# Two float32 transformer blocks on one core: in 24 pairs of feed-forward blocks, two chunks of the contraction are multiplied with Strassen's seven block products

## The chip, the cores and the metric

The kernel runs on one core of a Trainium2 chip. The metric is device time in microseconds (us), lower is better, as a median of several executions. The trace comes from one more execution, with the hardware profiler on.

## What is computed

The reference takes 256 tokens of width 2048 in float32 through two transformer blocks. What this change touches are the two feed-forward parts, one in each block, both with a hidden width of 5632:

```python
x = x + (jax.nn.silu(hf @ w_gate[layer]) * (hf @ w_up[layer])) @ w_down[layer]
```

`hf` is 256 x 2048 (normed tokens; the second block has the same line with its own weights), `w_gate` and `w_up` are 2048 x 5632, `w_down` is 5632 x 2048.

## The kernel before

**Tiling.** Every product is cut into blocks: 256 tokens by 512 output columns, kept in PSUM as 128 partitions x 1024 (two token tiles of 512 columns; `acc` has two such slots, which consecutive blocks use in turn). The contraction is cut into chunks of 128. Weights come from HBM as one stream of units; a unit is 128 x 1024 float32 (512 KB), that is two contraction chunks of one block's 512 columns. There are 844 units.

**Precision.** Each float32 value is split into a high part of type fp32r and the rest. ScalarE copies `raw` to `w_hi` (L913), VectorE subtracts to get `w_lo` (L1364), and TensorE adds up three products: w_hi·a_hi, w_hi·a_lo and w_lo·a_hi. A unit is therefore 2 chunks x 2 token tiles x 3 = 12 matmuls of 128 x 512 (L479): eight with `w_hi`, then four with `w_lo`.

**Order.** The engines run instruction lists in written order and meet at semaphores. `raw`, `w_hi` and `w_lo` are rings of four. ScalarE may write a slot of `w_hi` only when TensorE has done the unit that was there (`w_used`). In the feed-forward parts both ScalarE and VectorE stand four units ahead in their lists: at step i of a pair they split the unit i + 4, and that can begin when TensorE has done the unit i. SyncE reloads a slot of `raw` when VectorE has made its low part (`raw_read`).

**The feed-forward part** (`mlp`) has three groups of 3, 4 and 4 hidden blocks. For each hidden block p a *pair* of blocks is computed, gate and up, of 8 units each ("up pair"). ScalarE takes the gate block with a Silu (L1014, `gated`), VectorE multiplies it with the up block (L1419, `take_up`). During the next pair VectorE transposes the result with 16 instructions of 32 rows (L1499), ScalarE makes its high part (L1020, `hidden_hi`), VectorE its low part (L1461, `hidden_low`). After each group come four blocks, two pairs, of the down projection ("down pairs"), with 6 units per block in the first group and 8 in the others; VectorE adds each to x (L1413, `take_added`). After the third group the next norm is prepared as well.

## Time and profile before

| | us |
|---|---|
| median of 3 executions (2387.97 to 2388.83) | 2388.45 |
| the profiled execution | 2390.59 |
| its span, first to last instruction | 2388.8 |
| TensorE busy in the span | 2380.6 |
| VectorE busy in the span | 1727.6 |
| ScalarE busy in the span | 1145.1 |

Busy time is the time in which an engine has at least one instruction under way. TensorE's share says little by itself, since consecutive matmuls overlap in the records; the distance between their starts tells how fast it goes.

### The profile page before, as it was taken

How to read it: one execution, taken by the hardware profiler on the slowest of the kernel's cores; microseconds unless marked ns; L12 is line 12 of the kernel's file. 1: busy time of each engine (PE TensorE's matmuls, PEld its weight loads, DVE VectorE, ACT ScalarE, POOL GpSimd, SP SyncE). 2: the span in 40 equal slices, each digit the busy share in tenths (PEclk: the TensorE clock that was granted, in tenths of full speed). 3: DMA queues.
4: the chain of work that ended last, by engine and by line, in shares of the span. 5: the costliest groups of instructions: out<-in, count | busy, mean ns of one | idle time of the engine just before them, and what ended most of it. 6: DMA issues, size and time to landing. Idle time of an engine off the chain costs nothing.

```text
span 2388.8 us, 31593 instructions
## 1 busy us (share of the span) xinstructions
PE 2380.6 (100%) x10836; PEld 1983.8 (83%) x10836; DVE 1727.6 (72%) x2386; ACT 1145.1 (48%) x1561; POOL 12.8 (1%) x26
## 2 busy tenths in 40 slices
PE   9999999999999999999999999999999999999999
PEld 7988888888888888888888888888888888888887
DVE  7798887876567656668897977977656765666885
ACT  6554555644444434445554445454444443444553
POOL 1000000000000000000000000000000000000000
PEclk9999999999999999999999999999999999999999
DMA  8655555556565665556555564565655565565655
GB/s 294 240 176 185 167 168 175 187 188 207 189 198 178 208 194 189 198 177 196 187 191 200 180 213 161 193 202 187 208 188 199 178 209 193 189 197 180 206 191 168
DMA packets 126859, 461.97 MB, mean 193 GB/s; under 512 B 14096, under 2 KB 14736, under 8 KB 126112
## 3 DMA queue, kind: packets, MB, share of 16 engines
q1 hardware_dynamic: 123648, 446.49, 56.7%
q0 software_dynamic: 2816, 13.68, 1.7%
q8 instruction: 72, 1.18, 0.2%
q14 instruction: 35, 0.29, 0.0%
q10 hardware_dynamic: 288, 0.33, 0.0%
HBM read 458.35 MB, written 2.10 MB: 193 GB/s over the span
## 4 chain that ended last, share of the span: by engine, by line
PE 99%; ACT 0%; DMA 0%; DVE 0%; issue 0%; SPq 0%; DVEq 0%
PE acc L479 94%; PE acc L758 1%; PE acc L484 1%; PE po L741 1%; PE acc L672 1%; PE po L733 1%; PE pt L712 0%; PE acc L687 0%; PE acc L516 0%; PE pt L568 0%; DMA heads<-mem_in 0%; PE acc L657 0%; PE acc L694 0%; ACT tmp_a L1084 0%; PE po L516 0%; ACT tmp_b L1084 0%
## 5 line engine op out<-in xcount | busy, mean ns | idle before, releaser
L1364 DVE TENSOR_TENSOR w_lo<-raw,w_hi 128x1024 fp32r<-128x1024 f32 x844 | 1025.7, 1224 | 580.5 <-ACT w_hi L913 573.0
L913 ACT ACTIVATE w_hi<-raw 128x1024 fp32r<-128x1024 f32 x843 | 890.3, 1060 | 1028.7 <-PE acc L479 951.7
L479 PE MATMUL acc<-w_hi,norm_hi 128*128 128x512 f32 (+1 forms) x2228 | 867.2, 389 | 0.1
L479 PE MATMUL acc<-w_hi,norm_lo 128*128 128x512 f32 (+1 forms) x2228 | 864.0, 388 | 0.0
L479 PE MATMUL acc<-w_lo,norm_hi 128*128 128x512 f32 (+1 forms) x2228 | 592.7, 388 | 0.0
L479 PEld LDWEIGHTS acc<-w_hi,norm_hi 128*128 128x128 f32 x2228 | 418.3, 188 | 85.8 <-issue 0.8
L479 PEld LDWEIGHTS acc<-w_hi,norm_lo 128*128 128x128 f32 x2228 | 418.3, 188 | 85.0
L479 PEld LDWEIGHTS acc<-w_lo,norm_hi 128*128 128x128 f32 x2228 | 417.1, 188 | 85.8
L479 PE MATMUL acc<-w_hi,mix_hi 128*128 128x512 f32 x1088 | 424.7, 390 | 1.9 <-ACT w_hi L1162 1.9
L479 PE MATMUL acc<-w_hi,mix_lo 128*128 128x512 f32 x1088 | 423.8, 390 | 0.0
L479 PE MATMUL acc<-w_lo,mix_hi 128*128 128x512 f32 x1088 | 291.6, 390 | 0.0
L479 PEld LDWEIGHTS acc<-w_hi,mix_hi 128*128 128x128 f32 x1088 | 204.5, 188 | 44.7 <-ACT w_hi L1162 2.3
L479 PEld LDWEIGHTS acc<-w_lo,mix_hi 128*128 128x128 f32 x1088 | 204.8, 188 | 42.6
L479 PEld LDWEIGHTS acc<-w_hi,mix_lo 128*128 128x128 f32 x1088 | 204.5, 188 | 42.3
L1499 DVE STREAM_TRANSPOSE tmp_c<-tmp_b 32x256 f32<-32x256 f32 x352 | 153.3, 435 | 4.9
L1499 DVE STREAM_TRANSPOSE heads<-tmp_a 32x256 f32<-32x256 f32 x208 | 90.6, 435 | 3.1
L1499 DVE STREAM_TRANSPOSE tmp_c<-x 32x256 f32<-32x256 f32 x160 | 69.7, 436 | 2.6
L1413 DVE TENSOR_TENSOR x<-x,acc 128x1024 f32<-128x1024 f32 x36 | 43.9, 1219 | 7.2 <-PE acc L479 6.8
L1014 ACT ACTIVATE tmp_d<-acc,r_tok 128x512 f32<-128x512 f32 x44 | 27.9, 686 | 32.8 <-PE acc L479 32.8
L932 ACT ACTIVATE norm_hi<-tmp_c,vec 128x256 fp32r<-128x256 f32 x52 | 22.2, 498 | 35.4 <-DVE tmp_c L1499 35.4
L1020 ACT ACTIVATE mix_hi<-tmp_c 128x1024 f32 (+1 forms) x22 | 23.4, 1063 | 31.3 <-DVE tmp_c L1499 31.3
L1419 DVE SCALAR_TENSOR_TENSOR tmp_b<-acc,r_tok,tmp_d 128x512 f32<-128x512 f32 x44 | 31.0, 746 | 9.2 <-PE acc L479 9.2
(235 smaller groups left out, 912.9 us busy)
## 6 DMA issues: line engine op xcount, KB each, us to landing
raw<-stream SPq DMA_DIRECT2D x843, 512.0 KB, 4.2
heads<-x_in POOLq DMA_DIRECT2D x4, 512.0 KB, 9.2
x<-x_tok POOLq DMA_DIRECT2D x4, 512.0 KB, 7.4
x<-mem_tok POOLq DMA_DIRECT2D x2, 1024.0 KB, 6.9
x<-x_tok POOLq DMA_DIRECT2D x1, 2048.0 KB, 9.7
heads<-rows_in POOLq DMA_DIRECT2D x2, 1024.0 KB, 8.4
heads<-decay_in POOLq DMA_DIRECT2D x4, 512.0 KB, 5.2
heads<-mem_in SPq DMA_DIRECT2D x3, 512.0 KB, 7.4
```

Of the source, the lines that this page charges most:

```text
L479: last = pe.matmul(acc[:, slot, c * NB:c * NB + width], a[:, k * T + c * P:k * T + (c + 1) * P], w[:, s, kk * width:(kk + 1) * width], sta ...
L484: last = pe.matmul(acc[:, slot, c * T:(c + 1) * T], w[:, s, kk * NB + c * P:kk * NB + (c + 1) * P], a[:, k * T:(k + 1) * T], start=clear a ...
L672: last = pe.matmul(dst[:, at:at + width], src[:, q * T + t * P:q * T + (t + 1) * P], heads[:, k * T:k * T + width], start=t == 0 and i == ...
L733: last = pe.matmul(po[:, n % 2, t * width:(t + 1) * width], prob_t[:, kk * T + t * P:kk * T + (t + 1) * P], heads[:, v:v + width], start=t ...
L741: last = pe.matmul(po[:, n % 2, q0:T], heads[:, v:v + P], prob_t[:, kk * T + q0:(kk + 1) * T], start=kk == 0, stop=kk == TT - 1, skip_grou ...
L758: last = pe.matmul(acc[:, slot, c * T:(c + 1) * T], w[:, (first + ki) % RING, kk * NB + c * P:kk * NB + (c + 1) * P], a[:, k * T:(k + 1) * T],
L913: act.activation(w_hi[:, (units.fixed - 1) % RING, :], src, ACT.Copy).then_inc(w_hi_ready, 1)
L1014: last = act.activation(tile_of(tmp_d, t), tile_of(src, t), ACT.Silu, scale=r_col[:, t:t + 1])
L1364: dve.tensor_tensor(w_lo[:, s, :], src, w_hi[:, s, :].bitcast(F32), ALU.subtract)\
L1413: took(dve.tensor_tensor(x_of(b), x_of(b), by_tile(src), ALU.add))
L1419: last = dve.scalar_tensor_tensor(out=tile_of(dst, t), in0=tile_of(src, t), scalar=r_col[:, t:t + 1], in1=tile_of(other, t), op0=ALU.mult, ...
L1499: last = dve.transpose(to_rows[:, :, :, of * 32:(of + 1) * 32], rows[of * 32:(of + 1) * 32, :, :, to * 32:(to + 1) * 32])
```

## The change

In 12 pairs of each feed-forward part (9 up pairs and 3 down pairs), so 24 in all, the first unit of both blocks is taken out of the stream. These two units are a 2 x 2 arrangement of weight tiles of 128 x 512 (two contraction chunks, two blocks), and the activations that meet them are 2 x 2 tiles of 128 x 128 (two chunks, two token tiles). Before, these were eight tile products of three matmuls each. Now they are seven, in Strassen's form:

- GpSimd loads the four weight tiles with a DMA of 1 MB into `heads` when the pair before has been closed (`load_seven`). VectorE makes four sums of them (`seven_sums`). ScalarE makes the high parts of the seven operands in two copies of 4 and 3 tiles (`seven_hi`, parts 0 and 1), VectorE the low parts (`seven_lo`). The sums of activations are made twice for each feed-forward part and once more for each group that has such down pairs (`sums_raw`, `sums_hi`, `sums_lo`).
- **Opening**: late in the pair before, TensorE computes four of the seven products into the pair's four banks (`open_seven`, 12 matmuls).
- **Joining**: ScalarE copies the first bank out (`first_out`), VectorE combines the banks with four operations (`combine`), ScalarE writes one bank back (`third_in`).
- **Closing**: at the start of the pair, TensorE waits for these and adds the other three products (`close_seven`, 9 matmuls). Then both blocks go on with their remaining units, 7 instead of 8 (5 instead of 6 in the first group's down pair).

Since a pair's banks are written while the pair before is still in use, the pairs alternate between `acc` and the banks of `pt` and `po`, which the attention parts use. The loops of `mlp` are written out. The core of the diff (tables, GpSimd, TensorE, ScalarE, VectorE):

```diff
+SEVEN = [(g, "up", p) for g in range(len(GROUPS)) for p in range(0 if g else 2, GROUPS[g])]
+SEVEN += [(g, "down", p) for g in range(LAST_GROUP) for p in range(0 if g else 1, 2)]
+SEVEN.sort(key=lambda pair: (pair[0], pair[1] == "down", pair[2]))
+N_SEVEN = len(SEVEN)
...
+SEVEN_CUTS = ((0, 5), (5, 7))
...
+            def load_seven(j):
+                pool.dma_start(heads[:, L_TILE * T:L_TILE * T + 8 * NB].rearrange("p (a n) -> p a n", a=2)[:, :, 0:2 * NB],
+                               seven_in[j].rearrange("p (a n) -> p a n", a=2)).then_inc(seven_landed, 16)
+
+            for j in range(N_SEVEN):
+                if j:
+                    pool.wait_ge(seven_used, j)
+                else:
+                    pool.wait_ge(w_used, U_MLP_AT[0] + 2)
+                load_seven(j)
...
+            def products(j, terms, act, ready, clear):
+
+                sums = sums_at(j // N_SEVEN, hidden_sums(j))
+                pe.wait_ge(*ready)
+                for bank, of, tile in terms:
+                    if of[0] == "a":
+                        k, t = int(of[1]) - 1, int(of[2]) - 1
+                        at = slice(k * T + t * P, k * T + (t + 1) * P)
+                        a_hi, a_lo = act[0][:, at], act[1][:, at]
+                    else:
+                        at = (int(of[1]) - 1) * P
+                        a_hi, a_lo = (heads_r[:, (sums + i) * T + at:(sums + i) * T + at + P] for i in (0, 2))
+                    for i, (w, a) in enumerate(((hi7, a_hi), (hi7, a_lo), (lo7, a_hi))):
+                        last = pe.matmul(bank, a, w(tile), start=clear and i == 0, stop=i == 2, skip_group_check=True)
+                return last
+
+            def open_seven(j, act, ready):
+
+                c11, c12, c21, c22 = quarters_of(j)
+                pe.wait_ge(block_taken, first_of(j) - 2)
+                pe.wait_ge(seven_ready, 2 * j + 1)
+                pe.wait_ge(act_ready, sums_needed(j))
+                products(j, ((c11, "a11", W11), (c22, "s1", T1), (c12, "s2", T2), (c21, "s3", T3)), act, ready, True)\
+                    .then_inc(products_done, 1)
+
+            def close_seven(j, act, ready):
+
+                c11, c12, c21, c22 = quarters_of(j)
+                pe.wait_ge(seven_ready, 2 * j + 2)
+                pe.wait_ge(combined, j + 1)
+                pe.wait_ge(third_copied, j + 1)
+                products(j, ((c11, "a21", W21), (c12, "s4", W22), (c21, "a22", T4)), act, ready, False)\
+                    .then_inc(seven_used, 1)
...
+                    for p in range(n):
+                        pair = g, "up", p
+                        j = seventh(which, pair)
+                        if p == 1:
+                            base = operands.fixed
+                            hidden_ready[g] = operand_ready, base + 1
+                        if (g, p) == (0, 0):
+                            operands.add(len(cuts) - 1)
+                            two_in_parts(NU, norm, cuts, need)
+                        elif j is None:
+                            one_block(NU, norm, token_major=True)
+                            one_block(NU, norm, token_major=True, mid=opening(pair, 3))
+                        else:
+                            close_seven(j, norm, norm_ready)
+                            one_block(NU - 1, norm, k0=UK, token_major=True, opened=True)
+                            one_block(NU - 1, norm, k0=UK, token_major=True, opened=True,
+                                      mid=opening(pair, 2))
+                        operands.add(int(p > 0))
...
+                        else:
+                            after = lambda ki: down(ki + 1)
+                            close_seven(j, mix, hidden_ready[g])
+                            for i, (at, end) in enumerate(SEVEN_CUTS if p == 0 else ((0, nd - 1),)):
+                                for back in (1, 0):
+                                    one_block(nd - 1, mix, k0=UK, token_major=True, need=after, part=range(at, end),
+                                              back=back * (i > 0), opened=True,
+                                              mid=opening(pair, 4 if p == 0 else 2) if not i + back else None)
...
+            def seven_hi(j, part):
+
+                first, n = ((W11, 4), (W22, 3))[part]
+                if part == 0:
+                    act.wait_ge(seven_summed, j + 1)
+                act.activation(hi7(first, n), raw7(first, n), ACT.Copy).then_inc(seven_hi_ready, 1)
...
+            def first_out(j):
+
+                act.wait_ge(products_done, j + 1)
+                act.activation(u_first, quarters_of(j)[0], ACT.Copy).then_inc(first_copied, 1)
+
+            def third_in(j):
+
+                act.wait_ge(third_summed, j + 1)
+                act.activation(quarters_of(j)[2], u_third, ACT.Copy).then_inc(third_copied, 1)
...
+                def preparing(j, at):
+
+                    if j is None:
+                        return {}
+                    return {at: [lambda: seven_hi(j, 0)], at + 1: [lambda: seven_hi(j, 1)]}
+
+                def joining(j, at):
+
+                    if j is None:
+                        return {}
+                    return {at: [lambda: first_out(j)], at + 1: [lambda: third_in(j)]}
...
+                        if j is None:
+                            sums = {5: [lambda: sums_hi(which, False)], NU - 1: [gated]}
+                            steps(2 * NU, both(early, sums, preparing(after, 6), joining(after, 13)))
+                        else:
+                            sums = {10: [lambda: sums_hi(which, True)]} if p == 2 and g < LAST_GROUP else {}
+                            if after is None and g < LAST_GROUP:
+                                after_ = seventh(which, (g, "down", 1))
+                                ready_ = {}
+                            else:
+                                after_, ready_ = after, joining(after, 11)
+                            steps(2 * NU - 2, both(early, preparing(after_, 5), {NU - 2: [gated]}, sums, ready_))
...
+                            steps(2 * nd, both(turned_, joining(after, 9)))
+                        else:
+                            steps(2 * nd - 2, both(turned_, preparing(after, 6 if p == 0 else 5),
+                                                   joining(after, 2 * nd - 5 if nd > 6 else 9)))
...
+            def seven_sums(j):
+
+                dve.wait_ge(seven_landed, 16 * (j + 1))
+                dve.tensor_tensor(raw7(T3), raw7(W22), raw7(T1), ALU.subtract)
+                link(dve.tensor_tensor(raw7(T1), raw7(T1), raw7(W11), ALU.subtract))
+                link(dve.tensor_tensor(raw7(T2), raw7(W22), raw7(T1), ALU.subtract))
+                dve.tensor_tensor(raw7(T4), raw7(W21), raw7(T2), ALU.subtract).then_inc(seven_summed, 1)
+
+            def seven_lo(j, part):
+
+                first, n = ((W11, 4), (W22, 3))[part]
+                dve.wait_ge(seven_hi_ready, 2 * j + part + 1)
+                dve.tensor_tensor(lo7(first, n), raw7(first, n), hi7(first, n).bitcast(F32), ALU.subtract)\
+                    .then_inc(seven_ready, 1)
...
+            def sums_raw(which, hidden, used):
+
+                dve.wait_ge(seven_used, used)
+                src_hi, src_lo = (mix_hi, mix_lo) if hidden else (norm_hi, norm_lo)
+                at = sums_at(which, hidden) + 2
+                s1, s2, s3, s4 = (heads[:, at * T + i * P:at * T + (i + 1) * P] for i in range(4))
+                a11, a21, a12, a22 = (u_third[:, i * P:(i + 1) * P] for i in range(4))
+                link(dve.tensor_tensor(u_third, chunks(src_hi, 0, 2).bitcast(F32), chunks(src_lo, 0, 2).bitcast(F32), ALU.add))
+                link(dve.tensor_tensor(s1, a21, a22, ALU.add))
+                link(dve.tensor_tensor(s2, s1, a11, ALU.subtract))
+                dve.tensor_tensor(s3, a11, a21, ALU.subtract)
+                dve.tensor_tensor(s4, a12, s2, ALU.subtract).then_inc(act_summed, 1)
...
+            def combine(j):
+
+                c11, c12, c21, c22 = quarters_of(j)
+                dve.wait_ge(first_copied, j + 1)
+                link(dve.tensor_tensor(u_second, u_first, c12, ALU.add))
+                dve.tensor_tensor(u_third, u_second, c21, ALU.add).then_inc(third_summed, 1)
+                dve.tensor_tensor(c12, u_second, c22, ALU.add)
+                dve.wait_ge(third_summed, j + 1)
+                dve.tensor_tensor(c22, u_third, c22, ALU.add).then_inc(combined, 1)
...
+                def preparing(j, at):
+
+                    if j is None:
+                        return {}
+                    return {at: [lambda: seven_sums(j)], at + 3: [lambda: seven_lo(j, 0)],
+                            at + 4: [lambda: seven_lo(j, 1)]}
+
+                def joining(j, at):
+
+                    return {} if j is None else {at: [lambda: combine(j)]}
...
+                        early = {1: [lambda: turning(range(2))], 2: [lambda: turning(range(2, 4), True)],
+                                 5: [lambda: hidden_low(p - 1, tmp_c[:, :])]} if p else {}
+                        if j is None:
+                            sums = {3: [lambda: sums_raw(which, False, which * N_SEVEN)],
+                                    6: [lambda: sums_lo(which, False)], NU - 1: [gated], 2 * NU - 1: [take_up]}
+                            steps(2 * NU, both(early, preparing(after, 5), joining(after, 13), sums))
+                        else:
+                            sums, used = {}, which * N_SEVEN + (SEVEN.index((g, "up", 2)) if g < LAST_GROUP else 0)
+                            if p == 2 and g < LAST_GROUP:
+                                sums = {9: [lambda: sums_raw(which, True, used)], 11: [lambda: sums_lo(which, True)]}
+                            ready_ = joining(after, 12)
+                            if after is None and g < LAST_GROUP:
+                                after = seventh(which, (g, "down", 1))
+                            ends_ = {NU - 2: [lambda: gated(NU - 1)], 2 * NU - 3: [lambda: take_up(NU - 1)]}
+                            steps(2 * NU - 2, both(early, preparing(after, 4), sums, ready_, ends_))
+                    if g == LAST_GROUP:
+                        break
+                    for p in range(2):
+                        pair = g, "down", p
+                        j, after = (seventh(which, q) for q in all_pairs[all_pairs.index(pair):][:2])
+                        first, k = 2 * p, nd - 1
+                        if j is None:
+                            early = {i: [lambda i=i: turning((i,), i == 3)] for i in range(4)}
+                            ends_ = {5: [lambda: hidden_low(n - 1, tmp_c[:, :])],
+                                     9: [lambda: take_added(2 * nd - 2, 0)], 11: [lambda: take_added(2, 1)]}
+                            steps(2 * nd, both(early, ends_, joining(after, 10)))
+                            continue
+                        if p == 0:
+                            early = {0: [lambda: turning(range(2))], 1: [lambda: turning(range(2, 4), True)],
+                                     4: [lambda: hidden_low(n - 1, tmp_c[:, :])]}
+                            ends_ = {2 * k - 3: [lambda: take_added(2 * k - 2, first)],
+                                     2 * k - 1: [lambda: take_added(2, first + 1)]}
+                            ready_ = both(preparing(after, 5), joining(after, 2 * k - 2))
+                        else:
+                            early = {}
+                            ends_ = {k - 1: [lambda: take_added(k, first)], 2 * k - 1: [lambda: take_added(k, first + 1)]}
+                            ready_ = both(preparing(after, 4), joining(after, 2 * k - 2 if k > 5 else 9))
+                        steps(2 * k, both(early, ready_, ends_))
```

**VectorE, an up pair.** Before, in the loop body of `mlp`, from the second half of the transposes to `hidden_low` (REGISTER_ALU and ISA rows step counters):

```order
L1499 STREAM_TRANSPOSE tmp_c<-tmp_b 32x2x4x32 x8
L1362 REGISTER_ALU
L1364 TENSOR_TENSOR w_lo<-raw,w_hi 128x1024 [waits w_hi_ready]
L1362 REGISTER_ALU
L1364 TENSOR_TENSOR w_lo<-raw,w_hi 128x1024 [waits w_hi_ready]
L1362 REGISTER_ALU
L1364 TENSOR_TENSOR w_lo<-raw,w_hi 128x1024 [waits w_hi_ready]
L1460 REGISTER_ALU
L1461 ISA [waits hi_ready]
L1461 TENSOR_TENSOR mix_lo<-tmp_c,mix_hi 128x1024
```

The same place in the changed kernel, in the second group's second up pair, where L1598 is the low part of a unit, L1695 `hidden_low`, L1810 to L1813 `seven_sums` and L1819 `seven_lo`:

```order
L1733 STREAM_TRANSPOSE tmp_c<-tmp_b 32x2x4x32 x8
L1598 TENSOR_TENSOR w_lo<-raw,w_hi 128x1024 [waits w_hi_ready] x2
L1810 TENSOR_TENSOR heads<-heads 128x512 [waits seven_landed]
L1811 TENSOR_TENSOR heads<-heads 128x512
L1812 TENSOR_TENSOR heads<-heads 128x512 [waits dve_done]
L1813 TENSOR_TENSOR heads<-heads 128x512 [waits dve_done]
L1598 TENSOR_TENSOR w_lo<-raw,w_hi 128x1024 [waits w_hi_ready]
L1695 TENSOR_TENSOR mix_lo<-tmp_c,mix_hi 128x1024 [waits hi_ready]
L1598 TENSOR_TENSOR w_lo<-raw,w_hi 128x1024 [waits w_hi_ready] x2
L1819 TENSOR_TENSOR heads_r<-heads,heads_r 128x2048 [waits seven_hi_ready]
```

The four sums came in between the low parts of steps 4 and 5, and the tiles' first low part behind that of step 7.

**ScalarE, the same pair.** Before, up to `gated` (of three high parts of units between `hidden_hi` and it, the last):

```order
L912 REGISTER_ALU [waits raw_landed2]
L913 ACTIVATE w_hi<-raw 128x1024 [waits w_used]
L1009 ISA
L1010 REGISTER_ALU [waits block_taken]
L1014 ACTIVATE tmp_d<-acc,r_tok 128x512 [waits w_used]
L1014 ACTIVATE tmp_d<-acc,r_tok 128x512
```

Now, where L1249 is `hidden_hi`, L1090 the high part of a unit, L1187 `seven_hi` and L1243 `gated`:

```order
L1249 ACTIVATE mix_hi<-tmp_c 128x1024 [waits hidden_turned]
L1090 ACTIVATE w_hi<-raw 128x1024 [waits w_used,raw_landed0]
L1187 ACTIVATE heads_r<-heads 128x2048 [waits seven_summed]
L1090 ACTIVATE w_hi<-raw 128x1024 [waits w_used,raw_landed1]
L1187 ACTIVATE heads_r<-heads 128x1536
L1243 ACTIVATE tmp_d<-pt,r_tok 128x512 [waits w_used,block_taken]
L1243 ACTIVATE tmp_d<-pt,r_tok 128x512
L1090 ACTIVATE w_hi<-raw 128x1024 [waits w_used,raw_landed2]
```

Between the high parts of steps 5 and 7 now stand a wait for VectorE's sums, two large copies and the Silu.

**VectorE, the down pair of the first group.** Before, between the blocks added to x there were six low parts:

```order
L1413 TENSOR_TENSOR x<-x,acc 128x2x512 [waits w_used]
L1364 TENSOR_TENSOR w_lo<-raw,w_hi 128x1024 [waits w_hi_ready,block_taken]
L1364 TENSOR_TENSOR w_lo<-raw,w_hi 128x1024 [waits w_hi_ready] x5
L1413 TENSOR_TENSOR x<-x,acc 128x2x512 [waits w_used]
L1364 TENSOR_TENSOR w_lo<-raw,w_hi 128x1024 [waits w_hi_ready,block_taken]
```

Now (L1647 is `take_added`, L1846 to L1850 `combine`), from step 5 to the pair's end:

```order
L1647 TENSOR_TENSOR x<-x,pt 128x2x512 [waits w_used]
L1598 TENSOR_TENSOR w_lo<-raw,w_hi 128x1024 [waits w_hi_ready,block_taken]
L1598 TENSOR_TENSOR w_lo<-raw,w_hi 128x1024 [waits w_hi_ready] x2
L1819 TENSOR_TENSOR heads_r<-heads,heads_r 128x2048 [waits seven_hi_ready]
L1598 TENSOR_TENSOR w_lo<-raw,w_hi 128x1024 [waits w_hi_ready]
L1819 TENSOR_TENSOR heads_r<-heads,heads_r 128x1536 [waits seven_hi_ready]
L1598 TENSOR_TENSOR w_lo<-raw,w_hi 128x1024 [waits w_hi_ready]
L1846 TENSOR_TENSOR tmp_a<-tmp_a,acc 128x512 [waits first_copied]
L1847 TENSOR_TENSOR heads<-tmp_a,acc 128x512 [waits dve_done]
L1848 TENSOR_TENSOR acc<-tmp_a,acc 128x512
L1850 TENSOR_TENSOR acc<-heads,acc 128x512 [waits third_summed]
L1647 TENSOR_TENSOR x<-x,po 128x2x512 [waits w_used]
```

The joining of the next pair stands behind step 9 of this pair's 10.

## Rows read from the trace of the kernel before

**Rows 1.** The page: busy time of each engine, and TensorE's waits

```profile
PE 2380.6 (100%) x10836; PEld 1983.8 (83%) x10836; DVE 1727.6 (72%) x2386; ACT 1145.1 (48%) x1561; POOL 12.8 (1%) x26
PEclk9999999999999999999999999999999999999999
...
PE acc L479 <- ACT w_hi L1162: 1.9, 1, 1.9
```

**Rows 2.** The chain that ended last: start, us, what, instructions

```profile
428.11 731.72 PE acc L479 x3228
...
1454.20 922.09 PE acc L479 x4068
```

**Rows 3.** Timeline of TensorE and ScalarE, one up pair: start, us

```profile
675.50 0.39 PE L479 MATMUL acc<-w_hi,norm_hi 128*128 128x512 f32 x1
675.70 1.06 ACT L913 ACTIVATE w_hi<-raw 128x1024 fp32r<-128x1024 f32 x1 [1.60 <-PE acc L479]
...
686.49 1.06 ACT L1020 ACTIVATE mix_hi<-tmp_c 128x1024 f32 x1 [1.58 <-DVE tmp_c L1499]
...
687.46 1.05 ACT L913 ACTIVATE w_hi<-raw 128x1024 fp32r<-128x1024 f32 x1
...
694.74 1.27 ACT L1014 ACTIVATE tmp_d<-acc,r_tok 128x512 f32<-128x512 f32 x2 [1.66 <-PE acc L479]
...
695.89 1.06 ACT L913 ACTIVATE w_hi<-raw 128x1024 fp32r<-128x1024 f32 x1
```

**Rows 4.** Timeline of VectorE in the same pair

```profile
676.79 1.23 DVE L1364 TENSOR_TENSOR w_lo<-raw,w_hi 128x1024 fp32r<-128x1024 f32 x1 [1.07 <-ACT w_hi L913]
677.93 3.57 DVE L1499 STREAM_TRANSPOSE tmp_c<-tmp_b 32x256 f32<-32x256 f32 x8
681.51 1.23 DVE L1364 TENSOR_TENSOR w_lo<-raw,w_hi 128x1024 fp32r<-128x1024 f32 x1
682.77 3.60 DVE L1499 STREAM_TRANSPOSE tmp_c<-tmp_b 32x256 f32<-32x256 f32 x8
686.40 3.50 DVE L1364 TENSOR_TENSOR w_lo<-raw,w_hi 128x1024 fp32r<-128x1024 f32 x3
689.81 1.22 DVE L1461 TENSOR_TENSOR mix_lo<-tmp_c,mix_hi 128x1024 f32 x1
```

**Rows 5.** Timeline of VectorE, operations of 512 and 1024 columns

```profile
1182.52 0.68 DVE L1485 TENSOR_TENSOR tmp_b<-tmp_c,heads 128x512 f32<-128x512 f32 x1
1183.12 0.69 DVE L1486 TENSOR_TENSOR tmp_b<-tmp_c,heads 128x512 f32<-128x512 f32 x1
1183.84 1.23 DVE L1488 TENSOR_TENSOR tmp_a<-tmp_a,tmp_b 128x1024 f32<-128x1024 f32 x1
```

**Rows 6.** Groups by line and shape: busy us, mean ns | idle before

```profile
L1485 DVE TENSOR_TENSOR tmp_b<-acc,tab 128x512 f32<-128x512 f32 x9 | 6.1, 681 | 0.0
L1103 ACT ACTIVATE tmp_c<-pt 128x512 f32<-128x512 f32 x16 | 8.8, 589 | 1.6 <-PE pt L712 1.5
L1333 ACT ACTIVATE tmp_b<-tmp_a 128x1024 f32<-128x1024 f32 x3 | 3.2, 1062 | 0.7 <-DVE tmp_a L2113 0.6
L1337 ACT ACTIVATE tmp_b<-tmp_a 128x256 f32<-128x256 f32 x2 | 0.8, 416 | 3.0 <-DVE tmp_a L2137 3.0
```

**Rows 7.** DMA issues: count, KB each, median us to landing

```profile
raw<-stream SPq DMA_DIRECT2D x843, 512.0 KB, 4.2
heads<-rows_in POOLq DMA_DIRECT2D x2, 1024.0 KB, 8.4
```

**Rows 8.** Start of the run: timeline of TensorE, then a window with PEclk

```profile
8.40 0.55 PE L479 MATMUL acc<-w_hi,mix_hi 128*128 128x512 f32 x1 [1.93 <-ACT w_hi L1162]
...
9.18 0.63 PE L479 MATMUL acc<-w_hi,mix_hi 128*128 128x512 f32 x1
9.61 0.63 PE L479 MATMUL acc<-w_hi,mix_lo 128*128 128x512 f32 x1
...
9.00:12.00 3.00, 3.00 (x8) 2.33 (x8) 2.63 (x4) 2.24 (x4) 1.22 (x2) 0.50 1.02 395
```

More of the change, by code:

```diff
@@ L888, in _ @@
         def _(act):
[L889 to L890 removed]
+            raws, units, taken, rows, turned, hidden, squared_turns, finals, norms, kept_, scales, sums_made = (
+                Tally() for _ in range(12))
             job = [0]
@@ L1342, in _ @@
         def _(dve):
-            raws, units, ends, taken, his, squared, sums, roots_n, funcs, rows, own, evicted, roped, moved = (
-                Tally() for _ in range(14))
+            raws, units, ends, taken, his, squared, sums, roots_n, funcs, rows, own, evicted, roped, moved, sums_made = (
+                Tally() for _ in range(15))
             def link(ins):
```

397 lines of the change are left out of this document (239 added, 158 removed).

## The prediction, made before the changed kernel ran

> **What bounds the kernel now.** I read the page first: TensorE is busy for 2380.6 of 2388.8 us, VectorE for 72% and ScalarE for 48%, and its granted clock stands at nine tenths or more in all 40 slices, the higher of its two levels, 2.4 GHz [rows 1]. The list of TensorE's waits holds nothing in the feed-forward parts; its longest wait, 1.9 us, is at the start of the run [rows 1]. The chain in order of time then gives the price of a matmul: two stretches without a gap, 731.72 us for 3228 and 922.09 us for 4068 matmuls of 128 x 512, both 0.2267 us each [rows 2]. A unit of 12 takes 2.72 us. Both feed-forward parts lie inside these stretches, so TensorE alone sets their time, and it has no idle time that a new wait could hide in.
>
> Third, the timelines of one up pair, for how far the other engines run ahead. TensorE starts a unit at 675.50, ScalarE starts the high part that waited for this 0.20 later and takes 1.06, VectorE starts the low part at 676.79, that is 1.29 after TensorE [rows 3, 4]. That part belongs to a unit TensorE wants only 3 units, 8.16 us, later. These engines can be about 7 us late with ordinary units before TensorE notices.
>
> **What is removed.** Seven products instead of eight, three matmuls each, in 24 pairs: 72 matmuls x 0.2267 = 16.3 us [rows 2]. The matmuls that stay have the old shape and a weight load each, as before; I take the same price. DMA traffic does not change: 48 units of 512 KB become 24 loads of 1 MB. VectorE loses 48 low parts.
>
> **What is added, and where TensorE waits for it.** No ring of four covers the new waits. The opening needs the low part of the first four tiles (`seven_ready`), the closing needs `combined`. So I walk the lists. E(i) is the time at which TensorE has done unit i of a pair, from the start of the closing, if it never waits: 9 closing matmuls are 2.04, so E(i) = 2.04 + 2.72 i; the opening of the next pair is asked for at E(10) = 29.24 and takes 2.72. Units 11 to 14 and the next closing follow, E(14) = 42.84.
>
> Durations: VectorE's distance between starts is 1.14 for a low part, 3.58 and 3.63 for eight transposes, 1.26 from the second low part to its transposes [rows 4]; for 512 columns 0.60, or 0.72 where the next waits for the result; duration 0.69 [rows 5]. From 0.69 at 512 and 1.23 at 1024 columns it rises by 1.05 per 1000, so the operation of 2048 columns, which the trace does not have, takes 2.30, between one of 1024 (1.23) and two (2.46) [rows 5]. ScalarE: 0.416 at 256 and 1.062 at 1024 columns [rows 6] give 1.92 at 2048 and 1.49 at 1536, between 1.06 and 2.12; the next starts 0.09 before an end (686.49 to 687.46) and 1.15 after the start of the two Silus [rows 3]. From a VectorE end to a ScalarE or TensorE start I take 0.12: the transposes end at 686.37, ScalarE starts at 686.49 [rows 3, 4]. The Trainium skill (VectorE: DVE Perf Modes, "The TRN2 errata — SBUF-src ops pay a fixed extra latency per instruction") gives (N+151)/0.96 ns for a float32 tensor_tensor, 2.29 us at 2048 columns; by it the sum would be 0.2 lower.
>
> *Up pair with transposes, next pair opened in it* (p of 1, 2 and 3 in the second group, 1 and 2 in the third, 10 in all). VectorE: low part 1 at E(1) + 1.29 = 6.05, transposes 7.19, low part 2 at 10.77, transposes 12.03, low parts 3 and 4 at 15.66 and 16.80, the four sums from 17.94, done at 20.69 (0.60 + 0.72 + 0.73 + 0.69). ScalarE has stood at `seven_summed` since about 17.8. Behind it in its list are: the copy of four tiles from 20.81, high part 6 from 22.64, the copy of three tiles from 23.61, the Silus from 25.01, high part 7 from 26.16 to 27.22. VectorE, meanwhile, does low part 5 and `hidden_low`, waits for 6 and then for 7, starts that at 27.25, and `seven_lo` of four tiles at 28.39, done at 30.69. TensorE sees it at 30.81 and asked at 29.24: it waits 1.57. Times 10: **15.7**.
>
> *The down pair of the first group* (2). It has only ten units: the opening is asked for at E(8) = 23.80. No transposes: low part 4 starts at E(4) + 1.29 = 14.21, sums from 15.35 to 18.10, `take_added` to 19.23, low parts 5 and 6. ScalarE: 18.22 copy, 20.05 high part 6, 21.02 copy, 22.42 high part 7 to 23.48. Low part 7 at 23.51, `seven_lo` 24.65 to 26.95: TensorE waits 3.27. Its opening and units 9 and 10 then run: E(9) = 32.51, E(10) = 35.23. Low part 9 at 33.80, `combine` at 34.94. Its four operations, 0.68 each in PSUM [rows 6], take 0.72 + 0.60 + 0.60 + 0.68 = 2.60, to 37.54. The closing is asked for at E(10) and waits 2.43 more. Times 2: **11.4**.
>
> *The other openings.* The first down pair of the second group (2): transposes end at 12.3 there, low part 8 stands at 26.23, `seven_lo` ends at 29.67: wait 0.55, **1.1**. The normal pair ahead of the first such up pair (2) has 12 units before the opening at 32.64, but also the sums of the activations (1.95) in front: `seven_lo` ends at 32.84, wait 0.32, **0.6**. In the pairs with p = 0 (4) and the second down pair of the second group (2) there are no transposes: `seven_lo` ends at about 28.1 and 26.8, before 29.24, nothing. The first down pair of the first group prepares nothing: nothing.
>
> *The other closings* (22). In the pairs of 14 units `combine` stands behind low part 12: done at E(12) + 1.29 + 1.14 + 2.60 + 0.12 = 5.15 against 5.44. `third_in` (about 0.6, [rows 6]) ends before. Nothing, but the cover is 0.3, and 0.05 to 0.1 in the two kinds of down pair where `take_added` stands just ahead. If an operation with a PSUM output costs 0.2 more than one with a PSUM input, four of them put 0.5 on each, 11 in all; I take 0 and keep 3 for the range.
>
> *The loads.* `load_seven` starts when the pair before is closed, at 2.04, and is wanted at 17.94 or 15.35. A load of 1 MB on GpSimd's queue landed in 8.4 [rows 7]: 5 or more of cover, nothing. Beside it the stream (4.2 a unit, [rows 7]) may double its landing; a slot of `raw` is wanted about 8 after it comes free, and TensorE's own lead of 7 lies behind that.
>
> Sum: -16.3 + 15.7 + 11.4 + 1.1 + 0.6 = +12.5. On the profiled execution's 2390.6 (span 2388.8) that is 2403.1; that one lies 2.1 over the median, so I predict 2388.45 + 12.5 = **2401.0**.
>
> **The bounds.** With ScalarE's and VectorE's large operations at their upper ends (2.12, 1.59, 2.46 in place of 1.92, 1.49, 2.30) each late opening costs 0.46 more: 16 of them 7, so 2408. With the closings' 3 it is 2411. At their lower ends (1.06, 1.06, 1.23) rival A holds, 2379; not quite halfway there, with the chain 1.0 shorter, the ten up pairs cost 5.7, the down pairs of the first group 9.4 and the other openings nothing: -1.2, 2387.
>
> **Rivals.**
> *A, the waits stay hidden and the kernel is faster.* The place is the opening: if the large operations cost little more than 128 x 1024 (1.06 and 1.23), the chain from `seven_summed` to `seven_ready` is 0.86 + 0.43 + 1.07 = 2.36 shorter, the 10 up pairs wait for nothing and the down pairs of the first group for 0.9 + 2.4: -16.3 + 6.7 = -9.6, 2379. It decides from where the chain is 1.0 shorter (10 x 1.0 + 2 x 1.0 + 1.7 = 13.7 against 12.5). For it: the engines have 28% and 52% of idle time. Against it: every row of two sizes shows a cost that grows with the columns [rows 5, 6].
> *B, the granted clock falls.* At the start of the run TensorE stood for 1.93 before 8.40, and then the clock was 0.50, the level of 1.2 GHz, for the window 9 to 12, where matmuls started 0.43 apart instead of 0.23 [rows 8]. Eight of those cost 1.6. If the two waits of 3.27 and the two of 2.43 do this, +6.4: 2407; if the 10 of 1.57 do too, +16 more: 2423. Against it: around these waits TensorE is fully busy, while at 8.40 it had only four matmuls of 512 columns and then the gap behind it. The Trainium skill (TensorE: Matmul & The Clock Gate, "Loop structure matters more than you think") says that a wait of TensorE for data between bursts can put the clock back to its lower level; by that rule the first of these two numbers holds.
> *C, the loads are late.* If 1 MB beside the stream took 17 instead of 8.4, it would land at 19.0: the sums with transposes ahead move by 1.1 (10 times) and those wanted at 15.35 by 3.7 (2 in the first group; in the six openings that waited for nothing 2.5 or 1.3 of it reach TensorE): 11 + 7 + 13 = 31, 2432. Only [rows 7] speaks on it, and against.
> *D, no measurable change*: A's mechanism halfway, as above, 2384 to 2393.
>
> **How the numbers follow.** Forecast 0.60 (2393 to 2412); A 0.13; B 0.09; C 0.03; D 0.15. The range leaves out A, the upper half of B, and C, 0.2 in all: 2386 to 2414. About 0.2% (4.8) is what a measurement can tell from no change: slower by over that, above 2393.2, 0.72; within it 0.15; faster 0.13.
>
> **What would show it.** Right: in TensorE's waits, the opening matmuls (`open_seven`) waiting for VectorE's L1819, ten times about 1.6 and twice about 3.3, and the closing in the first group's down pair about 2.4, twice for `combine`; ScalarE waiting for `seven_summed` about 3 in each of the ten; all else in the feed-forward parts at 0.2267 per matmul, 72 matmuls fewer (10764). Wrong: openings without waits (A), PEclk below nine tenths in slices of the feed-forward parts (B), VectorE waiting for the DMA at L1810 (C), closings of 14-unit pairs that wait. I would be wrong above all if the length of the copies (L1187) or of L1819 is far from 1.92 and 2.30.

## The result, and the profile after

The changed kernel takes 2403.63 us (median of 4 executions, 2403.2 to 2407.3); the kernel before took 2388.64 beside it (2387.97 to 2389.14). The ratio is 1.0066, 95% interval 1.0049 to 1.0084: 15.0 us slower. The forecast was 2401.0, with 2386 to 2414 as range.

The page of the changed kernel, busy time of each engine and the granted clock by slices:

```profile
PE 2371.4 (99%) x10764; PEld 1970.5 (82%) x10764; DVE 1888.3 (79%) x2614; ACT 1189.5 (50%) x1615; POOL 29.7 (1%) x50
...
PEclk9999999999999999999999999999999999999999
```

Against [rows 1] there are 72 matmuls fewer, as the change says, and VectorE has 161 us more. The span is 2401.9. The clock looks untouched, but a slice is 60 us long; what lasts 3 us doesn't show in it.

TensorE's waits in the whole run (line waited for: us in total, times, longest), in a list that had nothing in the feed-forward parts before:

```profile
PE acc L734 <- issue: 13.6, 8, 3.0
PE pt L734 <- issue: 5.6, 6, 1.3
PE acc L734 <- DVE acc L1850: 4.6, 2, 2.3
```

L734 is the matmul of the seven products. The first two lines are 14 openings (ten waits of 1.27, two of 2.97 and two of 0.25), the last is two closings, which wait for `combine`. "Issue" says that the profile has no releaser for an opening, so the releaser has to be read from the other engines. One up pair, TensorE first (start, duration, idle time before), then ScalarE, then VectorE:

```profile
707.18 1.07 PE L586 MATMUL po<-w_lo,norm_hi 128*128 128x512 f32 x4
709.51 0.47 PE L734 MATMUL acc<-heads_r,norm_hi 128*128 128x512 f32 x1 [1.27 <-issue]
709.82 0.39 PE L734 MATMUL acc<-heads_r,norm_lo 128*128 128x512 f32 x1
```

```profile
699.61 1.92 ACT L1187 ACTIVATE heads_r<-heads 128x2048 fp32r<-128x2048 f32 x1 [3.04 <-DVE heads L1813]
701.43 1.04 ACT L1090 ACTIVATE w_hi<-raw 128x1024 fp32r<-128x1024 f32 x1
702.38 1.47 ACT L1187 ACTIVATE heads_r<-heads 128x1536 fp32r<-128x1536 f32 x1
703.75 1.25 ACT L1243 ACTIVATE tmp_d<-pt,r_tok 128x512 f32<-128x512 f32 x2
704.89 2.95 ACT L1090 ACTIVATE w_hi<-raw 128x1024 fp32r<-128x1024 f32 x3
```

```profile
702.50 1.23 DVE L1598 TENSOR_TENSOR w_lo<-raw,w_hi 128x1024 fp32r<-128x1024 f32 x1 [0.66 <-ACT w_hi L1090]
705.98 1.23 DVE L1598 TENSOR_TENSOR w_lo<-raw,w_hi 128x1024 fp32r<-128x1024 f32 x1 [2.25 <-ACT w_hi L1090]
707.12 2.29 DVE L1819 TENSOR_TENSOR heads_r<-heads,heads_r 128x2048 fp32r<-128x2048 f32 x1
```

Read backwards: the opening starts 0.10 after `seven_lo` (L1819) ends at 709.41. That stands behind low part 7 (705.98), for which VectorE idled 2.25, because ScalarE's high part 7 (704.89) stands behind two copies and the Silus. ScalarE itself had idled 3.04 for the four sums. So two engines idle in the 10 us in which TensorE's wait comes about. The last four matmuls of the unit before start at 707.18, 0.227 apart, so TensorE asked at 708.09 and waited 1.42.

The chain that ended last (start us, us, what) around the first group's down pair, and the second feed-forward part's opening of the same kind:

```profile
620.58 2.97 issue
623.55 4.58 PE acc L734 x12
628.13 2.77 PE po L586 x12
...
635.13 0.70 DVE acc L1850
635.83 0.09 issue
635.92 2.29 PE acc L734 x9
...
708.25 1.27 issue
709.51 3.00 PE acc L734 x12
...
1763.16 2.97 issue
1766.13 4.37 PE acc L734 x12
```

Twelve matmuls take 4.58 and 4.37 behind the gaps of 2.97, but 3.00 behind one of 1.27. (The chain counts to the end of the last matmul. From the first start to the start of the next unit it is 4.4, 4.2 and 2.8.) Windows around the first of them (the number behind the five engines is the granted clock):

```profile
622.00:624.00 2.00, 0.45 (x2) 0.44 (x3) 2.00 (x2) 0.00 (x0) 0.00 (x0) 0.99 0.79 207
624.00:626.00 2.00, 2.00 (x7) 1.51 (x6) 2.00 (x2) 0.00 (x0) 0.00 (x0) 0.50 0.42 143
626.00:628.00 2.00, 2.00 (x8) 1.58 (x7) 0.25 (x1) 0.00 (x0) 0.00 (x0) 0.66 0.63 223
628.00:630.00 2.00, 2.00 (x10) 1.66 (x9) 0.00 (x0) 0.00 (x0) 0.00 (x0) 1.00 0.00 0
```

TensorE idled, started again, and then had the lower level of its clock for some 3 us. Such a stretch is called a fall of the clock from here on. Behind the two closings (2.32) and the ten gaps of 1.27 the clock stayed at 1.00 in this execution.

Last, the groups that the forecast had to estimate (busy us, mean ns of one):

```profile
L1819 DVE TENSOR_TENSOR heads_r<-heads,heads_r 128x2048 fp32r<-128x2048 f32 x24 | 54.8, 2284 | 0.0
L1187 ACT ACTIVATE heads_r<-heads 128x2048 fp32r<-128x2048 f32 x24 | 46.1, 1920 | 57.7 <-DVE heads L1813 57.7
L1187 ACT ACTIVATE heads_r<-heads 128x1536 fp32r<-128x1536 f32 x24 | 35.3, 1473 | 0.0
L1846 DVE TENSOR_TENSOR tmp_a<-tmp_a,acc 128x512 f32<-128x512 f32 x10 | 6.8, 680 | 0.0
L1850 DVE TENSOR_TENSOR acc<-heads,acc 128x512 f32<-128x512 f32 x10 | 6.9, 689 | 0.0
```

### The profile page after: what moved, and what is told of

Same layout as the page of the kernel before. It is cut to its first block, busy times and chain, and to the rows that moved or that the text cites. A ratio compares the mean times of both kernels' runs of the same rounds, so it can differ in the third digit from the quotient of the medians.

```text
span 2401.9 us, 30801 instructions
## 1 busy us (share of the span) xinstructions
PE 2371.4 (99%) x10764; PEld 1970.5 (82%) x10764; DVE 1888.3 (79%) x2614; ACT 1189.5 (50%) x1615; POOL 29.7 (1%) x50
## 4 chain that ended last, share of the span: by engine, by line
PE 98%; issue 1%; DVE 0%; ACT 0%; DMA 0%; SPq 0%; ACTq 0%; DVEq 0%
PE acc L586 67%; PE pt L586 11%; PE po L586 10%; PE acc L734 2%; PE pt L734 2%; PE po L734 1%; PE acc L935 1%; PE acc L591 1%; PE po L918 1%; PE acc L849 1%; PE po L910 1%; PE pt L889 0%; PE acc L864 0%; PE acc L623 0%; PE pt L675 0%
## 5 line engine op out<-in xcount | busy, mean ns | idle before, releaser
L1598 DVE TENSOR_TENSOR w_lo<-raw,w_hi 128x1024 fp32r<-128x1024 f32 x796 | 965.7, 1223 | 441.8 <-ACT w_hi L1090 435.3
L1090 ACT ACTIVATE w_hi<-raw 128x1024 fp32r<-128x1024 f32 x795 | 833.4, 1058 | 893.0 <-PE acc L586 573.2
L586 PE MATMUL acc<-w_hi,norm_hi 128*128 128x512 f32 (+1 forms) x1524 | 593.4, 390 | 0.1
L586 PE MATMUL acc<-w_hi,norm_lo 128*128 128x512 f32 (+1 forms) x1524 | 590.2, 388 | 0.0
L586 PE MATMUL acc<-w_lo,norm_hi 128*128 128x512 f32 (+1 forms) x1524 | 404.5, 387 | 0.0
L586 PEld LDWEIGHTS acc<-w_hi,norm_hi 128*128 128x128 f32 x1524 | 286.1, 188 | 58.3 <-issue 0.8
L586 PEld LDWEIGHTS acc<-w_hi,norm_lo 128*128 128x128 f32 x1524 | 286.2, 188 | 57.6
L586 PEld LDWEIGHTS acc<-w_lo,norm_hi 128*128 128x128 f32 x1524 | 285.0, 188 | 58.3
L1187 ACT ACTIVATE heads_r<-heads 128x2048 fp32r<-128x2048 f32 (+1 forms) x48 | 81.4, 1696 | 57.7 <-DVE heads L1813 57.7
L586 PE MATMUL pt<-w_hi,norm_hi 128*128 128x512 f32 x280 | 108.9, 389 | 0.0
L586 PE MATMUL pt<-w_hi,norm_lo 128*128 128x512 f32 x280 | 108.9, 389 | 0.0
L586 PE MATMUL po<-w_hi,norm_hi 128*128 128x512 f32 x280 | 108.9, 389 | 0.0
L586 PE MATMUL po<-w_hi,norm_lo 128*128 128x512 f32 x280 | 108.9, 389 | 0.0
L1819 DVE TENSOR_TENSOR heads_r<-heads,heads_r 128x2048 fp32r<-128x2048 f32 (+1 forms) x48 | 96.9, 2018 | 0.0
```

Of the source, the lines that this page charges most:

```text
L586: last = pe.matmul(out_[:, c * NB:c * NB + width], a[:, k * T + c * P:k * T + (c + 1) * P], w[:, s, kk * width:(kk + 1) * width], start=cl ...
L1090: act.activation(w_hi[:, (units.fixed - 1) % RING, :], src, ACT.Copy).then_inc(w_hi_ready, 1)
L1187: act.activation(hi7(first, n), raw7(first, n), ACT.Copy).then_inc(seven_hi_ready, 1)
L1598: dve.tensor_tensor(w_lo[:, s, :], src, w_hi[:, s, :].bitcast(F32), ALU.subtract)\
L1819: dve.tensor_tensor(lo7(first, n), raw7(first, n), hi7(first, n).bitcast(F32), ALU.subtract)\
```

## The experiments

Two theories were tested. *Order*: each wait comes from where a step stands in a list, so moving it one or two places takes the wait away, and the 16.3 us of the removed matmuls are then free to be had. *Work*: VectorE and ScalarE have too much to do in front of an opening, and the wait moves to another place. Beside these, what a wait does to the clock. The diffs are against the changed kernel, cut to the lines that matter; the kernel before ran beside each, with medians of 2387.95 to 2388.16.

**1. `seven_lo` before low part 7** (up pairs; `low` is 3 in the changed kernel):

```diff
-                    return {at: [lambda: seven_sums(j)], at + 3: [lambda: seven_lo(j, 0)],
+                    return {at: [lambda: seven_sums(j)], at + low: [lambda: seven_lo(j, 0)],
...
-                            steps(2 * NU - 2, both(early, preparing(after, 4), sums, ready_, ends_))
+                            steps(2 * NU - 2, both(early, preparing(after, 4, low=2), sums, ready_, ends_))
```

> Against the changed kernel, one step of VectorE's list moves: in the up pairs seven_lo of the first four tiles stands behind low part 6 of the pair, no longer behind low part 7. Theory 1 (the wait of an opening comes from the order of the list: seven_lo stood behind low part 7, which waited for ScalarE's high part 7, which stood behind two copies and the Silus): high part 6 ends 23.7 after the start of the closing, low part 6 24.9, seven_lo 27.1, before TensorE asks at 29.2. The ten gaps of 1.27 go, and so does the small one of 0.25 in no case (it is in a down pair). The time falls by 10 x 1.42 and 10 x 0.08, 15.0, to 2388.6; the down pairs of the first group keep their gaps of 2.97 and 2.32. Theory 2 (the two engines have too much work in front of the opening, whatever the order): low part 7 is now late in its turn, unit 11 waits where the opening did, and the time stays between 2401 and 2406.

Measured: 2388.93 (10 executions, 2384.66 to 2391.51), ratio 1.0001 (0.9992 to 1.0011). All ten gaps of 1.27 are gone. VectorE does the same work in another order and idles no more in front of low part 7:

```profile
702.47 1.23 DVE L1598 TENSOR_TENSOR w_lo<-raw,w_hi 128x1024 fp32r<-128x1024 f32 x1 [0.66 <-ACT w_hi L1090]
703.61 2.28 DVE L1819 TENSOR_TENSOR heads_r<-heads,heads_r 128x2048 fp32r<-128x2048 f32 x1
705.94 2.36 DVE L1598 TENSOR_TENSOR w_lo<-raw,w_hi 128x1024 fp32r<-128x1024 f32 x2
```

*Order* holds: even the slowest execution lies 9 under the 2401 that *work* needed. That the median meets its text to 0.3 is partly luck, since the executions spread over 6.9 us (those of the kernel before over 1.8 to 2.6). Their mean granted clocks sort them. The two at 2384.7 and 2384.9 had a mean clock of 1.000; those at 2386.4, 2386.6 and 2388.2 had 0.999; the five from 2389.7 to 2391.5 had 0.997. The profiled one is that of 2389.67, with three falls, behind both gaps of 2.97 and one of the two of 2.32. Three falls at about 1.6 (experiment 4) taken off it give 2384.9 as an estimate, which is where the two fastest lie. So in those two no fall came, though nothing had been done to the gaps of 2.97.

**2. The Silus behind high part 7** (ScalarE's list alone):

```diff
-                            steps(2 * NU - 2, both(early, preparing(after_, 5), {NU - 2: [gated]}, sums, ready_))
+                            steps(2 * NU - 2, both(early, preparing(after_, 5), {NU - 1: [gated]}, sums, ready_))
```

> Against the changed kernel one step of ScalarE's list moves: in the up pairs the two Silus stand behind high part 7 of the pair, no longer ahead of it; VectorE's list is that of the changed kernel. By the walk high part 7, low part 7 and seven_lo come earlier by the two Silus, 1.14 from start to start, so the gaps of 1.27 shrink to 0.13, and the 1.42 of each to about 0.3: 10 x 1.1 = 11 less, 2392.5. If ScalarE's Silus were not in the chain that the opening waits for, nothing changes, 2403.6.

Measured: 2392.82 (10 executions, 2390.24 to 2394.11), ratio 1.0018 (1.0009 to 1.0028): 10.8 less than the changed kernel. The ten gaps are 0.12 long. The chain runs over ScalarE's list, as the walk had it.

**3. The first group's down pair** (VectorE; ScalarE's two copies and its part of the joining stand one step earlier likewise):

```diff
-                            ready_ = both(preparing(after, 4), joining(after, 2 * k - 2 if k > 5 else 9))
+                            ready_ = both(preparing(after, 4 if g else 3), joining(after, 2 * k - 2 if k > 5 else 8))
```

> Against the changed kernel only the second down pair of the first group is altered: VectorE's four sums stand behind low part 3 (were 4) and seven_lo behind low parts 6 and 7 (were 7 and 8), the combining behind low part 8 (was 9), ScalarE's steps one earlier too. By the walk seven_lo ends at about 23.1 of 23.8 and the combining at about 30 of 31.9, so both gaps of each such pair go. Theory 1 (the granted clock falls because of the opening's long wait): with the wait the fall goes too, 2 x (3.1 + 2.5) and another 3.0 for the matmuls at the lower level, 14.2 in all, to 2389.4. Theory 2 (the clock falls there for another reason, e.g. it would fall at this place of the run anyway): 11.2, to 2392.4, and a PEclk of about 0.5 is still seen near 624. Theory 3 (too much work, the gap moves to the next unit): no more than 3 us less than 2403.6.

Measured: 2389.94 (10 executions, 2388.92 to 2391.72), ratio 1.0007 (0.9998 to 1.0017), 13.7 less. The closings' gaps are gone, those of the openings shrank from 2.97 to 0.25, and the twelve matmuls behind them take 3.00 in the chain, as behind 1.27:

```profile
620.71 0.25 issue
620.96 3.00 PE acc L734 x12
623.96 5.44 PE po L586 x24
```

No fall is left in the profiled execution. So the clock fell because of the wait and not because of the place.

**4. Longer and shorter gaps.** `seven_lo` one low part later (`low=4`), two later (`low=5`), and one later with half of the Silus behind high part 8:

```diff
-{NU - 2: [gated]}
+{NU - 2: [lambda: gated(range(1))], NU: [lambda: gated(range(1, TT))]}
```

> Against the changed kernel, seven_lo in the up pairs stands one low part later on VectorE (behind low part 8 in place of 7), so each of the ten gaps of 1.27 grows by one low part, 1.14, to about 2.4; the openings that waited for nothing (4 pairs without transposes) come near it, with up to 0.1 to 0.5 each. Theory 1 (the granted clock falls only from waits of about 3 us, as the gaps of 2.97 did and those of 2.32 did not): 10 x 1.14 + 1 = +12.4, 2416. Theory 2 (the fall depends on what came before it, not on the length of the gap): with gaps of 2.4 it falls in some of the ten, 1.5 to 1.7 more each, 2418 to 2432.

> Against the changed kernel, seven_lo in the up pairs stands two low parts later on VectorE (behind low part 9), so the ten gaps of 1.27 become 3.54. Theory 1 (from about 3 us on every gap drops the granted clock, as all gaps of 2.97 did): the ten gaps cost 10 x 2.28, and each of the ten openings behind them takes 1.5 longer (4.3 in place of 2.8): 2403.6 + 22.8 + 15 + 1 for the pairs without transposes = 2442. Theory 2 (the fall is a matter of chance at any length, 6 of 10 as with gaps of 2.40): 2436.

> Against the run with seven_lo one low part later (gaps of 2.40, 6 of 10 with a clock fall), the second of the two Silus in an up pair stands behind high part 8, so the ten gaps are shorter by 0.57: 1.83. Theory 1 (the chance of a fall rises with the length of the gap, none of 20 at 1.27, 6 of 10 at 2.40, 6 of 6 at 2.97): between 0 and 4 falls at 1.83; 2426.9 - 5.7 - (2 to 6) x 1.5 = 2412 to 2418. Theory 2 (above some 1.3 the length doesn't matter): about 6 falls of 10 again, 2421.

Measured: 2426.86 (4 executions, 2423.71 to 2428.5), 2457.66 (2455.91 to 2458.82) and 2413.17 (2410.63 to 2419.1). The first is 11 over the 2416 that its text had for the longer gaps alone. Two gaps of the same length in it, one without a fall and one with:

```profile
712.99 0.47 PE L734 MATMUL acc<-heads_r,norm_hi 128*128 128x512 f32 x1 [2.40 <-issue]
713.29 0.40 PE L734 MATMUL acc<-heads_r,norm_lo 128*128 128x512 f32 x1
...
713.76 2.21 PE L734 MATMUL acc<-heads_r 128*128 128x512 f32 x9
...
758.49 0.47 PE L734 MATMUL pt<-heads_r,norm_hi 128*128 128x512 f32 x1 [2.40 <-issue]
758.80 0.40 PE L734 MATMUL pt<-heads_r,norm_lo 128*128 128x512 f32 x1
...
759.26 2.43 PE L734 MATMUL po<-heads_r 128*128 128x512 f32 x6
761.49 1.48 PE L734 MATMUL pt<-heads_r 128*128 128x512 f32 x3
```

Six matmuls of the second take longer than nine of the first. Counted over the profiled executions of all kernels with such gaps, one execution of each (a fall: the twelve matmuls take 4.0 to 5.3 in place of 2.8, from the first start to the next unit's):

| idle time before an opening, us | gaps | falls of the clock |
|---|---|---|
| 1.27 | 20 | 0 |
| 1.83 | 10 | 2 |
| 2.00 | 4 | 3 |
| 2.40 | 10 | 6 |
| 2.97 | 12 | 12 |
| 3.54 | 10 | 10 |

A fall cost 1.2 to 1.6 us, in three of them 2.4. So length counts, as theory 1 of the third text had it, but there is no sharp edge: between 1.8 and 2.4 it is a matter of chance. The same kernel can also have another count in its next execution. With gaps of 1.83 the profiled execution took 2412.15, at a mean clock of 0.997, and another took 2419.1, at 0.994. And the 12 of 12 at 2.97 are no certainty, by the two fastest executions of experiment 1. The second text was too low by 16 us: I had given the 4 pairs without transposes 1 us in all, and they got gaps of 2.00, with 3 falls (4 x 2.15 + 3 x 1.5 = 13). With these, and 10 x 2.28 + 10 x 1.6 for the others, the sum is 2456. This explains the spread of experiment 1 as well: two gaps of 2.97 and two of 2.32 were left in it, and none to four of them drop the clock. Four falls at 1.6 are 6.4 of the 6.9; the two gaps of 2.32 alone could give no more than half of that.

**5. Both repairs** (1 and 3), then **6. all four places**: the same with `low=2` in the normal pair ahead, in the second group's first down pair and in the first group's second (the third change, which holds the repair of experiment 3 too):

```diff
-                            steps(2 * NU, both(early, preparing(after, 5), joining(after, 13), sums))
+                            steps(2 * NU, both(early, preparing(after, 5, low=2), joining(after, 13), sums))
...
-                            ready_ = both(preparing(after, 5), joining(after, 2 * k - 2))
+                            ready_ = both(preparing(after, 5, low=2), joining(after, 2 * k - 2))
...
-                            ready_ = both(preparing(after, 4), joining(after, 2 * k - 2 if k > 5 else 9))
+                            ready_ = both(preparing(after, 4 if g else 3, low=3 if g else 2), joining(after, 2 * k - 2 if k > 5 else 8))
```

> Both of the alterations before this one together. If the forecast's sum was right in its first term, 72 matmuls x 0.2267 = 16.3, and all waits but 2 x 0.4 and 2 x 0.13 are gone, the time is 2388.6 - 16.3 + 1.1 = 2373.4, ratio to the kernel before 0.994. Rival: the two repairs compete for the same idle time of VectorE or shift the later pairs, and less than 29 us comes back; a time above 2378 would say so. Second rival: a matmul of the changed kernel costs more than 0.2267 (10764 of them; 0.0003 each would be 3 us), seen as more busy time with no gap.

> Both repairs as in the run that joined them, and seven_lo one low part earlier in three more kinds of pair: the normal pair ahead of the first one by seven products, the first down pair of the second group, the second down pair of the first. There are no gaps of 0.25 left (4) and no late opening in the normal pair (2): 4 x 0.5 + 2 x 0.13 = 2.3 less than 2374.6, 2372.3. That would be the kernel before less 72 matmuls of 0.2267, within 0.5. If instead the openings' matmuls are dearer than others (the one at 0.31), the gain is under 1.

Measured: 2374.55 (5 executions), ratio 0.9942 (0.9929 to 0.9956), then 2371.97 (5 executions, 2371.36 to 2373.9), ratio 0.9930 (0.9916 to 0.9944). The first is 1.2 over its text, since two gaps of 0.25 were left in the repaired pairs, where the walk had none; each costs 0.5 with the dearer first matmul behind it. The last is 16.0 faster than the kernel before, and 31.7 faster than the changed one. Its list of TensorE's waits is as empty in the feed-forward parts as before the change, and its chain has the repaired pair in bare units:

```profile
614.07 8.16 PE po L586 x36
622.23 2.72 PE acc L734 x12
624.95 5.44 PE po L586 x24
630.39 2.04 PE acc L734 x9
```

Its feed-forward stretches run from 427.70 to 1151.28 and from 1445.65 to 2359.61, 723.58 and 913.96, against 731.72 and 922.09 [rows 2]: 16.3 less in sum. The products with Strassen's form have the price of all others, and *work* as a theory has fallen: nothing was taken off VectorE or ScalarE.

**7. The late joining alone**, put back into the fastest kernel:

> Against the fastest kernel so far (all four lists repaired, 2372.0) only the combining in the second down pair of the first group is put back to where the changed kernel has it, behind low part 9 on VectorE and high part 9 on ScalarE. Theory 1 (the closing's wait is its own, by the order of the list: low part 9 starts 1.29 behind unit 9 and is followed by 2.60 of combining, whatever the opening did): the two gaps of 2.32 are back, 2 x 2.45 = 4.9, 2376.9, plus up to 1 for each that drops the clock. Theory 2 (in the changed kernel the closing was late because the opening ahead of it had been late): no gap, 2372. On the clock: 2 of 12 gaps of 2.32 behind a late opening dropped it, against 6 of 10 of nearly the same length (2.40) in up pairs; if it is the late opening 12 us earlier that spares the closing, both gaps here drop the clock and the closings' nine matmuls take 3.1 in place of 2.1.

Measured: 2378.61 (5 executions, 2378.0 to 2380.99), ratio 0.9960 (0.9946 to 0.9975), 6.6 over experiment 6. Both gaps of 2.32 are back, without any late opening ahead: the closing's wait is its own.

```profile
622.51 2.72 PE acc L734 x12
...
632.20 0.70 DVE acc L1850
632.90 0.09 issue
632.99 3.88 PE acc L734 x9
```

This one of the two dropped the clock in the profiled execution (3.88 for the nine matmuls; 2.29 without a fall in the changed kernel). With the closings of the kernels above that makes 3 falls of 14, against 6 of 10 behind openings' gaps of nearly the same length, 2.40. So something beside the length counts; whether a late opening shortly before spares a closing is left open.

## Why the prediction held, and which term was off

The direction and the mechanism of the waits were right, and TensorE waits at the places of the walk and at no others. One term, the first group's down pair, was too small, since its argument against a fall of the clock failed. The time came out 2.6 us over the forecast. The chain's stretches give the sum without the start of the run: the changed kernel has 425.94 to 1165.31 and 1459.68 to 2389.42, that is 739.37 + 929.74 against [rows 2], +15.3. The start of the run, untouched by the change, was 2.2 shorter in this execution (span +13.1). It had gaps of 0.15 and 0.37 where the kernel before had one of 1.93, and no fall behind them, while the kernel before had one there [rows 8]:

```profile
9.00:12.00 3.00, 3.00 (x15) 2.43 (x14) 2.52 (x4) 2.40 (x4) 1.20 (x2) 1.00 1.03 421
```

So the +15.3 of the two stretches is the change's own price, and the medians' +15.0 agrees with it. By terms:

| term | forecast | measured |
|---|---|---|
| 72 matmuls fewer | -16.3 | -16.3 (experiment 6) |
| ten openings in up pairs | +15.7 | 10 x 1.54 = +15.4 |
| first group's down pair, 2 | +11.4 | 2 x 7.4 = +14.8 |
| first down pair, second group, 2 | +1.1 | 2 x 0.55 = +1.1 |
| normal pair ahead, 2 | +0.6 | +0.3 |
| all other openings and closings | 0 | 0 |

- *Up pairs.* One of them takes 44.38 from closing to closing (681.05 to 725.43 for the units behind it), against 42.84 without a wait. The wait is 1.42 for 1.57, since `seven_lo` ended 30.56 after the start of the closing and not 30.69; the first matmuls behind a gap start 0.31 apart instead of 0.227, so that the twelve take about 0.1 more.
- *The large operations*, on which I said the forecast hung most, took 1.92, 1.47 and 2.28 for 1.92, 1.49 and 2.30. The Trainium skill's figure (VectorE: DVE Perf Modes, "The TRN2 errata — SBUF-src ops pay a fixed extra latency per instruction") was 2.29, and this trace agrees with it. Rival A, which needed them cheap, was out with that.
- *The first group's down pair* is the term that was mis-sized. Its waits are 3.13 (idle 2.97 behind the last matmul) and 2.48 for 3.27 and 2.43, but behind both openings the clock fell, 1.6 and 1.4 more for the twelve matmuls. That is rival B in half: of the four waits that I named in it, the two longer ones did it in the profiled execution. The sign that I had named for B, PEclk below nine tenths in a slice, could not have shown it: a slice of 60 us with one such fall still has 0.97. I had given B 0.09, on the argument that TensorE is fully busy around these waits; that argument failed, since in the gap itself it is not, however full the work around it is. A forecast with the 3 us would have been 2404.
- The Trainium skill's rule (TensorE: Matmul & The Clock Gate, "Loop structure matters more than you think") is that a long wait for data between matmuls puts the clock back. The profiled executions bear it out for gaps of 2.97 and more (22 of 22), and it did not show at 1.27 (0 of 20). The step from it to 2407, with a fall behind all four waits, was mine: the two closings' waits had none.
- *Closings* of the pairs of 14 units had a cover of 0.3 by the walk, and none waited: VectorE's operations with an output in PSUM took 0.69 (L1850), as those with an input there (0.68, L1846). The 3 us that I kept for them weren't needed.
- *Rival C* is out: the 1 MB loads landed in 6.7 (median of 24), and VectorE waited for none of them. *D* is out with the interval of the ratio.

Open: one of the four executions of the changed kernel took 2407.3. Two more falls of the clock, at its two gaps of 2.32, would fit both its time and its mean clock, 0.997 against 0.999 in the other three, but that execution has no trace that would show where they were. Open too is what decides whether a gap of 1.8 to 3.0 drops the clock.

## What to carry to other kernels

When a change shortens the bounding engine's work but adds steps to the others, walk the instruction lists in time for each kind of place: the share of idle time of the other engines (21% and 50% here) says nothing on whether a step is in time. Where such a step stands behind one that waits for a third engine, move it ahead of it first; here such moves in four kinds of place, with no work removed, turned +15.0 us into -16.0. And a gap of TensorE as long as those of 2 to 3 us here is to be priced with a fall of the clock too, 1.5 us more each, as a chance and not as a certainty. When one kernel's executions spread wider than its neighbour's, compare their mean clocks before explaining a difference of a few us.

## What the runs showed of the hardware

- The granted clock of a TensorE that is fully busy before and after fell behind single idle times of 1.83 to 2.40 us in 11 of 24 openings, behind 2.97 and 3.54 in all 22, to the lower level, for some 3 us. That is one profiled execution per kernel; two executions of experiment 1 with a mean clock of 1.000 speak for gaps of 2.97 without a fall.
- Such falls make the executions of one kernel differ: 6.9 us between ten executions with four such gaps (experiment 1). In experiment 6, with none in the feed-forward parts, the four executions at a mean clock of 1.000 lie within 0.7; the fifth, 1.8 above the highest of them, is the profiled one, which had a fall at the start of the run, behind a gap of 1.63.
- The first matmuls behind any gap are 0.31 apart instead of 0.227, at a granted clock of 1.00: about 0.1 us on top of each wait.
